# Cached values: every second page weighed on VectorE, the others as moving operand on TensorE

**Profiler page.** One profiled execution on the slowest core, in us unless ns is written; L12 is line 12 of the kernel. 1 busy time (PEld: TensorE's weight loads), 2 busy tenths in 40 slices (PEclk: granted clock), 3 DMA queues, 4 the chain that ended last, 5 costly groups with the idle time before them and its releaser, 6 DMA issues.

```text
span 2084.9 us, 24818 instructions
## 1 busy us (share of the span) xinstructions
PE 1780.6 (85%) x8590; PEld 954.2 (46%) x8590; DVE 1391.4 (67%) x3067; ACT 747.5 (36%) x2066; POOL 872.0 (42%) x763
## 2 busy tenths in 40 slices
PE   8997869997778888977878899879899987899786
PEld 5853348776434343533433345344344532336231
DVE  2787724423577787577787865877867578786665
ACT  0121310000323464444345543433454444344442
POOL 3888424231224443343343333434323444544542
PEclk9998967765889999998998999999879999999999
DMA  7553173361679999999899899999979999999996
GB/s 256 157 193 120 42 227 86 101 260 51 258 280 350 370 389 357 354 379 362 307 389 382 330 354 351 391 344 368 369 292 344 348 385 383 420 413 388 410 404 276
DMA packets 117916, 637.99 MB, mean 306 GB/s; under 512 B 12788, under 2 KB 27124, under 8 KB 50336
## 3 DMA queue, kind: packets, MB, share of 16 engines
q0 software_dynamic: 85792, 580.97, 72.5%
q1 hardware_dynamic: 32000, 55.44, 7.3%
HBM read 623.62 MB, written 12.66 MB: 305 GB/s over the span
## 4 chain that ended last, share of the span: by engine, by line
PE 37%; DVE 21%; DMA 10%; ACT 4%; issue 3%; POOL 0%; ACTq 0%; DVEq 0%; POOLq 0%
PE ps L1827 25%; DMA p_ring<-in_peer_uv_dram,p_idx 9%; DVE p_ring L2220 7%; PE ps L1776 4%; PE ps L1752 2%; ACT L2066 1%; PE ps L1720 1%; ACT p_dg L2073 1%; DVE p_work L2195 1%; DVE p_ia L2196 1%; DVE p_work L2193 1%; ACT p_wgt L2068 1%; PE ps L1722 1%; PE ps L1894 1%; DVE p_work L2152 1%
## 5 line engine op out<-in xcount | busy, mean ns | idle before, releaser
L1827 PE MATMUL ps<-p_ring,p_dg 128*128 128x512 f32 x2048 | 1007.8, 639 | 212.2 <-ACT p_dg L2073 203.6
L1645 POOL DMA_INDIRECT p_ring<-in_peer_uv_dram,p_idx x512 | 597.1, 1166 | 939.1 <-PE ps L1827 859.8
L2220 DVE CUSTOM_DVE_ANT_0 p_ring<-p_ring,share 128x1024 f32<-128x1024 f32 x512 | 614.8, 1226 | 219.6 <-DMA p_ring<-in_peer_uv_dram,p_idx 208.8
L1827 PEld LDWEIGHTS ps<-p_ring,p_dg 128*128 128x128 f32 x2048 | 396.2, 203 | 734.9 <-issue 418.5
L2066 ACT ACTIVATE p_gel<-p_dot 128x1 f32<-128x1 f32 x512 | 102.4, 200 | 617.0 <-DVE p_dot L2220 585.3
L2073 ACT ACTIVATE p_dg<-table_long,p_wgt 128x128 f32<-128x128 f32 x512 | 205.6, 401 | 16.8
L2068 ACT ACTIVATE p_wgt<-p_gel,p_gate 128x1 f32<-128x1 f32 x512 | 150.8, 294 | 16.6
L276 PE MATMUL ps<-xT,w_ring 128*128 128x268 f32 x448 | 105.0, 398 | 9.4 <-DMA xT<-in_xT_dram 6.2
L301 PE MATMUL ps<-w_ring,xT 128*128 128x512 f32 (+1 forms) x224 | 106.4, 632 | 4.6 <-ACT zone L403 4.6
L1137 POOL DMA_INDIRECT vring<-in_cache_v_dram,idx x64 | 63.4, 990 | 99.8 <-PE ps L943 83.1
L2066 ACT ACT_TABLE_LOAD x58 | 74.4, 1283 | 75.4 <-DVE p_dot L2220 74.9
(11 more groups left out here) (466 smaller groups left out, 1880.5 us busy)
## 6 DMA issues: line engine op xcount, KB each, us to landing
w_ring<-in_w_in_dram SPq DMA_DIRECT2D x5, 2048.0 KB, 9.4
p_ring<-in_peer_uv_dram,p_idx POOLq DMA_INDIRECT x512, 9.0
w_out<-in_w_out_dram SPq DMA_DIRECT2D x2, 2048.0 KB, 12.1
wq<-in_pk_wq_dram SPq DMA_DIRECT2D x1, 4096.0 KB, 28.7
zone<-d_in SPq DMA_DIRECT2D x3, 1280.0 KB, 10.8
d_in<-w_out SPq DMA_DIRECT2D x9, 256.0 KB, 3.9
xT<-in_xT_dram SPq DMA_DIRECT2D x4, 536.0 KB, 6.0
zone<-in_w_in_dram SPq DMA_DIRECT2D x1, 2048.0 KB, 12.2
```

The source lines that it names most:

```text
L1645: pool.indirect_dma_start(out=dst, out_offset=None, in_=io[table], in_offset=bass.IndirectOffsetOnAxis(ap=at, axis=0)).then_inc(s_to, 16)
L1827: mm = pe.matmul(acc[:, a, :], dg[:, j % DG, :], Vr[:, j % R, a * 512:(a + 1) * 512], start=(at == 0), stop=(at == SLOTS - 1), skip_group_ ...
L2220: dve.tensor_tensor_reduce(Ur[:, r, :], Ur[:, r, :], x, 1.0, 0.0, ALU.mult, ALU.add, dot[:, j % RC:j % RC + 1]).then_inc(s_dot, 1)
```

**Starting point.**

| what | before |
|---|---|
| time, median of 3 runs (lowest, highest) | 2065.49 us (2063.14, 2085.25) |
| time and span of the profiled execution | 2086.71 us, 2084.9 us |
| busy PE, DVE, ACT, POOL | 1780.6, 1391.4, 747.5, 872.0 us |
| mean granted TensorE clock | 0.901 of full |
| the 64 value pages on TensorE | first at 320.4 us, last at 499.4 us |
| first product of the expert phase | 522.07 us |

**Task.**

```python
def diff_attn_sample(q, k, v, lam, cache_k, cache_v, page_table):
    v_past = cache_v[page_table].reshape(B, -1, DF_HEADS, DF_DV)
    ...
    vals = jnp.concatenate([v_past.astype(v.dtype), v], axis=1)
    return diff_combine(q, keys, vals, kpos[None, :] <= qpos[:, None], lam)

def diff_combine(q, k, v, mask, lam):
    ...
    att = p[:, 0] - lam.astype(jnp.float32) * p[:, 1]
    return jnp.einsum('bhqk,bkhd->bqhd', att.astype(v.dtype), v)
```

**Modification.** A page with an even number in its sample now is the moving operand of one product of 512 columns. The weights are 32 columns of a zeroed tile (`attZ`), of which the four of the page's sample hold its attention; the sums of all samples and heads form 32 rows (sample, head) of one bank, each with all 512 values. A page with an odd number is weighed on VectorE, head by head, and summed over the sample's pages into one of three tiles (`accB`), which lie where the prompt's values were, once these are written to memory. One product with a column block of ones adds such a sum over its 128 rows to the same bank. At the end ScalarE keeps of each row its own head (`own4`), and one product with `rows4` brings the 32 rows to eight. `PAGES_AT` is set anew, and `DVE_PAGES_AT` places VectorE's pages. The slot of a page comes free by its own engine.

```diff
-        PAGES_AT = {"scores": 6, "level": 4, "chain": 3, "exps": 8, "turned": 6, "normed": 6}
+        PAGES_AT = {"scores": 2, "level": 2, "chain": 2, "exps": 7, "turned": 8}
+        DVE_PAGES_AT = {"scores": 2, "level": 2, "chain": 1, "exps": 6, "turned": 6}
...
                     if ti and l < len(levels) - 1:
                         state_products(2 * l)
+                        pages(PAGES_AT["level"])
...
                     if ti and l < len(levels) - 1:
                         state_products(2 * l + 1)
+                    if ti:
                         pages(PAGES_AT["level"])
...
-            pages_left = iter(range(NPAGES))
+            def steps_of_pages():
+
+                for b in range(NB):
+                    for g in range(0, NPG, 2):
+                        yield b, g
+                    if b:
+                        yield b - 1, None
+                yield NB - 1, None
+
+            pages_left = steps_of_pages()
...
-                for p in itertools.islice(pages_left, n):
-                    b, g = divmod(p, NPG)
+                for b, g in itertools.islice(pages_left, n):
+                    if g is None:
+                        pe.wait_ge(s_weighed, NPG // 2 * (b + 1))
+                        at = own_rows - NH - NH * b
+                        pe.matmul(ps[0:own_rows, 1, :], ones4[:, at:at + own_rows], accB[b % 3], start=False, stop=(b == NB - 1),
+                                  skip_group_check=True).then_inc(s_added, 1)
+                        continue
+                    p = NPG * b + g
                     pe.wait_ge(s_kv[p % VR], KEYS_DONE + 16 * (p // VR + 1))
-                    for h in range(NH):
-                        mm = pe.matmul(ps[:, 1, h * NB + b:h * NB + b + 1], vring[:, p % VR, h * DV:(h + 1) * DV], attB[:, g, b, h:h + 1],
-                                       start=False, stop=(g == NPG - 1), skip_group_check=True)
-                    mm.then_inc(s_used, 1)
+                    pe.matmul(ps[0:own_rows, 1, :], attZ_of(b, g), vring[:, p % VR, :], start=False, stop=False,
+                              skip_group_check=True).then_inc(s_used, 1)
...
-            pages(PAGES_AT["normed"])
...
                     if p >= VR:
-                        pool.wait_ge(s_used, p - VR + 1)
+                        b, g = divmod(p - VR, NPG)
+                        pool.wait_ge((s_used, s_weighed)[g % 2], NPG // 2 * b + g // 2 + 1)
...
+            weighed_left = iter([(b, g) for b in range(NB) for g in range(1, NPG, 2)])
+
+            def weigh_pages(n):
+
+                for b, g in itertools.islice(weighed_left, n):
+                    p = NPG * b + g
+                    if g == 1 and b >= 3:
+                        dve.wait_ge(s_added, b - 2)
+                    dve.wait_ge(s_kv[p % VR], KEYS_DONE + 16 * (p // VR + 1))
+                    for h in range(NH):
+                        hs = slice(h * DV, (h + 1) * DV)
+                        page, weight, total = vring[:, p % VR, hs], attB[:, g, b, h:h + 1], accB[b % 3][:, hs]
+                        if g == 1:
+                            last = dve.tensor_scalar(total, page, weight, None, ALU.mult)
+                        else:
+                            last = dve.scalar_tensor_tensor(total, page, weight, total, ALU.mult, ALU.add)
+                    link(last, s_weighed)
...
+                link(dve.tensor_copy(attZ_in, attB[:, 0:NPG:2, :, :]), s_own_dve)
+                dve.wait_ge(s_spill, 16 * N_SPILL)
...
+            weigh_pages(DVE_PAGES_AT["exps"])
             finish(FT - 1, P, values_of(FT), 0)
...
             link(dve.tensor_tensor(pr8[:, 0:NH, :], pr8[:, 0:NH, :], pr8[:, NH:, :], ALU.add), s_first_dve)
+            weigh_pages(DVE_PAGES_AT["turned"])
             dve.wait_ge(s_g2, 48)
             for step in range(2, FSTEPS):
                 finish(FT - 1, P, values_of(FT), step)
+            weigh_pages(NPAGES)
             dve.wait_ge(s_first_pe, 3)
```

More of the change, by code:

```diff
@@ L586, in phase_rwkv @@
         y, sq = ysq[:, 0, :], ysq[:, 1, :]
+        om = sq[0:NB * NH, :]
         stat = sb("stat", [P, 4, 8])
@@ L603, in phase_rwkv @@
         own_cols = sb("own_cols", [P, 5, HP, NB])
-        oT = sb("oT", [P, NH, NB])
+        own_rows = NB * NH
+        attZ = tok[:, 0, 1:4, :].rearrange("p q n -> p (q n)")[:, 0:NPG // 2 * NB * (own_rows + NH)]
+        attZ_of = lambda b, g: attZ[:, g // 2 * NB * (own_rows + NH) + own_rows * b:][:, 0:own_rows]
+        attZ_in = attZ.rearrange("p (g b w) -> p g b w", g=NPG // 2, w=own_rows + NH)[:, :, :, 0:NH]
+        accB = [m.vtok[:, 1 + j, :] for j in range(3)]
+        ones4 = sb("ones4", [P, 2 * own_rows - NH])
         own_gates, own_rks = tok[0:NB, 0, 0, :], sb("own_rks", [NB, 8])
@@ L652, in phase_rwkv @@
         s_used, s_spill, s_g2 = sem("used"), sem("spill"), sem("g2")
+        s_weighed, s_added = sem("weighed"), sem("added")
         s_kv = m.s_page[0:VR]
@@ L668, in phase_rwkv @@
         FSTEPS = 6
+        N_SPILL = 7 * (NT - FT) + 3
         levels_before = [sum(len(t[2]) for t in tiles[:i]) for i in range(NTL)]
@@ L681, in _ @@
             sp.dma_start(m.g2late[:, :], io["g2"]).then_inc(s_g2, 16)
-            n_spill = 0
             for u in range(FT, NT):
@@ L689, in _ @@
                 sp.dma_start(m.d_q[u], m.qT[:, :, P * u:P * u + P]).then_inc(s_spill, 16)
-                n_spill += 7
             sp.dma_start(m.d_kT, m.kT[:, :, :]).then_inc(s_spill, 16)
@@ L693, in _ @@
             sp.dma_start(m.d_vm, m.vmeta[:, :]).then_inc(s_spill, 16)
-            n_spill += 3
             sp.wait_ge(s_own_pe, PE_DONE["so"])
             sp.dma_start(m.vtok[0:NMETA, NT, :], m.vmeta[:, :]).then_inc(s_vm, 16)
-            sp.wait_ge(s_spill, 16 * n_spill)
+            sp.wait_ge(s_spill, 16 * N_SPILL)
             sp.wait_ge(s_own_act, ACT_DONE["cols_own"])
@@ L929, in own_values @@
                 pe.wait_ge(s_own_dve, DVE_DONE["att"])
-                for h in range(NH):
-                    mm = pe.matmul(ps[:, 1, h * NB:(h + 1) * NB], m.vtok[0:NB, NT, h * DV:(h + 1) * DV], attD[:, :, h],
-                                   start=(h == 0), stop=False, skip_group_check=True)
+                mm = pe.matmul(ps[0:own_rows, 1, :], attD[:, :, :].rearrange("r b h -> r (b h)"), m.vtok[0:NB, NT, :], start=True, stop=False,
+                               skip_group_check=True)
                 mm.then_inc(s_own_pe, 1)
-            pages_left = iter(range(NPAGES))
-            def pages(n):
-                for p in itertools.islice(pages_left, n):
-                    b, g = divmod(p, NPG)
+            def steps_of_pages():
[6 more added lines that the diff above has]
+            pages_left = steps_of_pages()
+            def pages(n):
+                for b, g in itertools.islice(pages_left, n):
[6 more added lines that the diff above has]
+                    p = NPG * b + g
                     pe.wait_ge(s_kv[p % VR], KEYS_DONE + 16 * (p // VR + 1))
-                    for h in range(NH):
-                        mm = pe.matmul(ps[:, 1, h * NB + b:h * NB + b + 1], vring[:, p % VR, h * DV:(h + 1) * DV], attB[:, g, b, h:h + 1],
-                                       start=False, stop=(g == NPG - 1), skip_group_check=True)
-                    mm.then_inc(s_used, 1)
+                    pe.matmul(ps[0:own_rows, 1, :], attZ_of(b, g), vring[:, p % VR, :], start=False, stop=False,
+                              skip_group_check=True).then_inc(s_used, 1)
             for u in range(FT, NT):
@@ L1038, in _ @@
             pe.wait_ge(s_own_act, ACT_DONE["soc"])
-            for h in range(NH):
-                mm = pe.transpose(ps[0:NB, 1, h * DV:(h + 1) * DV], oT[:, h, :], c("ident"))
+            mm = pe.matmul(ps[0:NB, 1, :], c("rows4")[0:own_rows, 0:NB], om, start=True, stop=True)
             mm.then_inc(s_own_pe, 1)
@@ L1116, in _ @@
                                ACT.Copy).then_inc(m.s_trc, 1)
-            act.wait_ge(s_used, NPAGES)
-            act.activation(oT[:, :, :], ps[:, 1, 0:NH * NB].rearrange("p (h b) -> p h b", h=NH), ACT.Copy).then_inc(s_own_act, 1)
+            act.wait_ge(s_added, NB)
+            for h in range(NH):
+                hs = slice(h * DV, (h + 1) * DV)
+                ins = act.activation(om[:, hs], ps[0:own_rows, 1, hs], ACT.Copy, scale=c("own4")[0:own_rows, h:h + 1])
+            ins.then_inc(s_own_act, 1)
             act.wait_ge(s_own_pe, PE_DONE["os"])
@@ L1166, in _ @@
             for k in range(1, 4):
-                end = at + 6
-                fetch(at, end)
-                at = end
+                fetch(at, 12 * k)
+                at = 12 * k
                 state_values(k)
@@ L1181, in prepare @@
                 nw = wide(ti)
+                if ti:
+                    weigh_pages(DVE_PAGES_AT["scores"])
                 for at in range(4):
@@ L1199, in prepare @@
                                                four(c(f"lev{lev}")[0:n, 0:nw]), ALU.mult), s_Tc)
+                    if ti:
```

(16 more changed lines are left out.)

**Predicted.** It took TensorE, working through dependent steps and cached pages in order ahead of the expert phase, as the bound; 35 us gained less 10 us for VectorE's pages saves 25 us, giving 2040 us, between 2022 and 2062.

**After the run.** The kernel now needs 1.6% less time.

The kernel takes 2048.46 us (median of 8 runs, 2034.67 to 2057.45) against 2077.85 us before (8 runs; the 2065.49 us ahead of the prediction was the median of three of them), 29.4 us less in the medians. The ratio is 0.9841, with a 95% interval of 0.9805 to 0.9876: 1.6% faster, which is about 33 us, between 26 and 41. The profiled executions, spans 2084.9 and 2040.3 us, differ by more, 44.6 us, in part because the expert phase behind the change took 7.6 us less in the later one. In the six profiled kernels of this study it took 1554 to 1568 us (span less the start of its first product), without regard to what had been changed, so the stretch ahead of it is what can be compared: the first expert product starts at 485.11 us in place of 522.07, 37.0 us earlier.

What follows compares the result with a forecast made beforehand.

Steps and rivals of the forecast that it cites:

- fewer steps on TensorE: Ahead of the expert phase, 40 steps replace 64 pages on TensorE, all but one before the late projection.
- no less than a page before; what counts is that 40 steps replace 64: TensorE ahead of the expert phase: a 512-column step takes about 1.25 us, a page before 1.32 us; the saving is the count.
- Two groups of pages that stand bare on the path go: Six pages of 5.93 us and the last sixteen, 26.78 us, leave the path: about 5 and about 25 us saved.
- Some 5 us more from fewer pages after the scores and in the chain of dependent steps: After the scores and in the chain TensorE takes fewer pages, which gives some 5 us more.
- VectorE's pages, 37 us, mostly hidden, 10 us back: VectorE's 32 pages at 1.15 us hide mostly behind TensorE; twelve around the first tile's softmax and the six-slot ring cost 10 us.
- A saving of 25 us, which should reach the end whole: Whole kernel: 35 us less 10 leaves 25 us, all kept at the end because the expert phase waits for this one.
- the three stages that were to shrink: Scores and chain some 5 us, late projection about 5 us, layer norm about 25 us: 35 us in sum.

**Why the prediction was right in time and wrong in its main step.**

The forecast was 2040 us, a saving of 25 us. Measured were 29.4 us between the medians (2077.85 and 2048.46 us), and about 33 us by the ratio, whose interval is 0.9805 to 0.9876. Direction and size held. The cause that it named, fewer steps on TensorE, gives half of the saving when it is tried alone, and shows none on top of the cause that it left out.

**The main cause.** The gain comes from turning the product round, and by way of TensorE's clock. Before, with pages as weights and one column moving, the engine was granted 0.74 of 2.4 GHz on the mean of the stage up to the first tile's scores, and through the last sixteen pages 0.56 and then 0.50, the lower of its two levels, though it was busy all the time. With the product turned round and all 64 pages left on TensorE at their old places, nothing given to VectorE, the granted clock was 0.93 to 1.00 in every stage in which pages were taken, the kernel took 0.98 of the time before (0.9726 to 0.9874), and the expert phase began at 483.95 us; with the whole change 0.9841 and 485.11 us, before 522.07 us. Work that was not changed at all became 21.5 us shorter by it (82.6 to 61.1 us), the pages themselves 17.4 us (84.5 to 67.1 us). The page "TensorE: Matmul & The Clock Gate" of the Trainium skill, section "Part 1: The HAM clock gate", has two levels, 1.2 and 2.4 GHz. The trace agrees with the levels, and from 480.0 to 499.7 us it shows the lower one with the engine busy 19.70 of 19.70 us by the profile. Which property of the turned product raised the clock was not tried apart.

**The step that failed: a turned product costs "no less than a page before; what counts is that 40 steps replace 64".** The forecast priced a step at about 1.25 us, from the 16 half passes of the second half of the late projection (10.0 us), against 1.32 us for a page before, and so gave the form of the product no gain. As a price this was near: with the whole change a step took 1.16 us (46.5 us for 40), with the turned product alone a page 1.05 us. But both prices came from stretches of mixed clock, and the clock was taken as given. The weight loads of the half passes, in the kernel before, show its two levels; the last line is their stretch with the engines' busy times, the granted clock (0.71), DMA share and GB/s:

```profile
462.18 0.34 PEld L969 LDWEIGHTS ps<-w_out,mixA 128*128 128x128 f32 x1 [0.52 <-issue]
...
463.03 0.34 PEld L969 LDWEIGHTS ps<-w_out,mixA 128*128 128x128 f32 x1 [0.52 <-issue]
...
468.85 0.19 PEld L969 LDWEIGHTS ps<-w_out,mixA 128*128 128x128 f32 x1 [0.24 <-issue]
469.28 0.19 PEld L969 LDWEIGHTS ps<-w_out,mixA 128*128 128x128 f32 x1 [0.24 <-issue]
...
461.18:471.10 9.92, 9.92 (x18) 4.04 (x18) 0.00 (x0) 0.00 (x0) 2.05 (x3) 0.71 0.34 100
```

They start 0.85 us apart at first and 0.43 us apart later. At the upper level a page costs nearly the same in both forms, 0.91 us before and 0.86 us turned round; but the instructions being replaced were what held the clock down. With the turned product alone the expert phase began 38.1 us earlier, and no page had left TensorE. Fewer steps alone gave less: with every second page on VectorE and TensorE's pages in the old form, the kernel took 0.9899 of the time before (0.9852 to 0.9946), and the expert phase began at 503.76 us, 18.3 us earlier. On top of the turned product the split shows no gain: 485.11 us with the whole change, which places the pages otherwise too, against 483.95 us.

**Two groups of pages that stand bare on the path go, about 5 us for six pages inside the late projection and 25 us for sixteen in the layer norm: right as to these stages, but not by moving pages.** The six pages vanished, and their stage shrank by 12.5 us, 5.93 of it the pages and most of the rest unchanged products at a clock of 1.00 in place of 0.74; the sixteen became one sum, and the layer-norm stage went from 30.6 to 3.6 us. But pages that leave a bare place have to be put elsewhere. With the old kernel's pages merely placed so that both groups were empty, the time was 0.9993 of before (0.9953 to 1.0034): these stages saved 36.3 us, and those ahead grew by 38.0 us. With the product turned round alone the sixteen still stood in the layer norm, for 17.5 us, and the kernel was as fast as the whole change.

**Some 5 us more from fewer pages after the scores and in the chain of dependent steps: 12.1 us.** The stage up to the first tile's scores went from 93.5 to 81.4 us at a clock of 0.94 in place of 0.74; with the turned product and all pages on TensorE it took 75.5 us, so what shortened it was not the smaller number of pages there.

**VectorE's pages, 37 us, mostly hidden, 10 us back: 14.6 us back.** The price was well estimated (27.9 and 7.0 us, 34.9 in all; an add at 128 columns 353 ns, a product 285 ns). In the stage up to the first tile's scores they were mostly hidden, as TensorE waited 4.6 us for pages there. Around the softmax they were not: this stage grew from 29.1 to 43.7 us, TensorE busy for 26.86 of them. GpSimd waited 16.25 us for VectorE to free a slot, and TensorE then 6.51 us for the page (with all pages on TensorE in the turned form GpSimd also waited 15.0 us, for TensorE). With the 4 MB load of the query weights out of the way this stage still took 41.7 us, so that load isn't the main reason. With all pages on TensorE it took 25.5 us, but then 14 pages stood there and not 24; whether VectorE, the shared ring or the number of pages weighs most stays open.

**"A saving of 25 us, which should reach the end whole": right.** 37.0 us were saved at the first expert product in the profiled pair, and 29.4 us in the medians; the expert phase varied by 14 us from one profiled kernel to another without regard to what had been changed.

That the sum came out near is in part luck: its errors cancelled. Ahead of the expert phase the three stages that were to shrink gave 51.6 us where 35 were forecast, much of it from a granted clock that the forecast took as given, and the softmax took 14.6 us back where 10 were.

**What to carry to other kernels.**

Before work is moved off a busy TensorE, read its granted clock in that stretch, and price the alternatives at one clock level: a group's mean over a mixed stretch can hide a factor of two (half passes 0.85 and 0.43 us apart in one group here). In this kernel the products with pages as weights and one moving column kept the granted clock low for the unchanged products around them as well (82.6 us, and 61.1 us once the pages were turned round); where such products stand, turn them round, and try that alone before adding a second engine. If two engines eat from one ring in turn, the slower one's other duties can become the faster one's waits, as with the 6.51 us that TensorE waited for a page here.

**What the runs showed of the hardware that was not expected.**

- A fully busy TensorE at the lower clock: 9.70 of 9.70 us busy and a granted clock of 0.50 at the end of the last sixteen pages, which took 1.67 us each (26.78 us), while four pages behind other products ran at 1.00 and 0.91 us each.
- The turned product kept 1.00 through the same sixteen pages with waits for gathers in between (17.47 us busy of 19.7 in the layer-norm stage).
- Weight loads follow the clock too: a load of 128 columns of a page lasts 0.19 us in the median at the upper level and 0.33 us at the lower. Half products of the old form, each with such a load, came 0.11 us apart at the upper level (3.63 us for 32) and 0.21 us apart where the clock was mostly at the lower (26.78 us for 128). The Trainium skill, page "TensorE: Matmul & The Clock Gate", section "LDWEIGHTS (loading the stationary operand)", divides the columns by 1.2 for the time of a weight load in ns, so 107 ns for 128 columns as an estimate; the distance between the loads at the upper level (0.11 us) is near that, while the distance at the lower (0.21 us) and the loads' own lengths are not.
